# A hybrid conv/pool/conformer trunk on eight cores: forty weight blocks a layer as seven products of quarters, with contiguous weights and a third ring slot

## The diff under test

In each layer 40 of the blocks (4 for `az`, 24 merge gates `mg`, 4 for `bz`, 8 for `wo`) are no longer computed as a plain product. The 2048 x 256 block is split into four quarters (two halves of the contraction, two halves of the columns), and the tokens into two halves. `seven` forms the result from seven products of 1024 x 128 weights by 528 or 512 tokens, that is 7 x 8 x 2 = 112 matmuls of 264 or 256 tokens, where the plain block takes 2 x 16 x 3 = 96 of 352 in the first layer and 2 x 16 x 2 = 64 of 512 in the second. VectorE forms four sums of weight quarters a block (`wsum`), and four sums of activation quarters once a layer for xn (`xsum`) and once for acc (`asum`). ScalarE copies partial results from bank to bank (`copy`), and VectorE joins two of the four quarters of the result (`c12`, `c22`; in `wo` five additions into the residual).

Beside that: the host lays weights and x out so that a partition's part of a transfer is contiguous; the ring has three slots; the first block is loaded in two halves, and x's first tile as four transfers on two queues; the opening computes only its first block tile by tile; the residual is stored and reloaded as a whole; results are written in place and stored from there; DVE's wait chain of the taps has its own semaphore; the memory is laid out anew.

```diff
-    pool_w = nc.dram_tensor("pool_w", [DEPTH, 4, 256, 256], F32, kind="ExternalInput").ap()
-    w_bo = nc.dram_tensor("w_branch_out", [DEPTH, 3, E, D], F32, kind="ExternalInput").ap()
-    w_o = nc.dram_tensor("w_o", [DEPTH, D, D], F32, kind="ExternalInput").ap()
-    w_pg = nc.dram_tensor("w_ple_gate", [DEPTH, D, D], F32, kind="ExternalInput").ap()
-    w_pp = nc.dram_tensor("w_ple_proj", [DEPTH, PLE, D], F32, kind="ExternalInput").ap()
-    h_keep = nc.dram_tensor("h_keep", [6 * 128, TL], F32, kind="Internal").ap()
+    w_in = nc.dram_tensor("w_in", [DEPTH, 60, 128, 4, 8, 128], F32, kind="ExternalInput").ap()
+    pool_w = nc.dram_tensor("pool_w", [DEPTH, 4, 128, 2, 256], F32, kind="ExternalInput").ap()
+    w_bo = nc.dram_tensor("w_branch_out", [DEPTH, 3, 4, 128, 8, 512], F32, kind="ExternalInput").ap()
+    w_o = nc.dram_tensor("w_o", [DEPTH, 8, 128, 4, 8, 128], F32, kind="ExternalInput").ap()
+    w_pg = nc.dram_tensor("w_ple_gate", [DEPTH, 8, 128, 4, 8, 128], F32, kind="ExternalInput").ap()
+    w_pp = nc.dram_tensor("w_ple_proj", [DEPTH, 8, 128, 2, 256], F32, kind="ExternalInput").ap()
+    h_keep = nc.dram_tensor("h_keep", [16, 128, 1056], F32, kind="Internal").ap()
     outT = nc.dram_tensor("outT", [D, TOK], F32, kind="ExternalOutput").ap()
...
+            def main(name, src, wide=False, halves=None):
+                s = nr[0] % 3
                 nr[0] += 1
                 place[name] = s
                 order.append(name)
-                if len(order) > 2:
-                    W.wait_ge(mm_done, *left_by.get(order[-3], ()))
-                dst = ring[:, s, :, :]
-                if wide:
-                    dst = dst.rearrange("p (k a) c -> p k (a c)", a=2)
-                ring_in[s].then_inc(g.dma_start(out=dst, in_=src.rearrange("(k p) c -> p k c", p=128)), *name)
+                if len(order) > 3:
+                    left(order[-4])
+                if halves is not None:
+                    for c in range(2):
+                        half_in[halves + c].then_inc(g.dma_start(out=ring[:, s, 2 * c:2 * c + 2, :, :], in_=src[:, 2 * c:2 * c + 2, :, :]), *name)
...
             sides = []
@@ -185,24 +247,29 @@
                 place[name] = s
                 sides.append(name)
                 if len(sides) > 2:
...
+            def seven(blk, src, src_ready, ts, ts_name, LO, by):
+                Th = (TL - LO) // 2
+                n = Th // 2
+                s = place[blk]
+                ws = sm[:, NTH[blk] % 2, :, :, :]
+                a11, a12, a21, a22 = (ring[:, s, i, :, :] for i in range(4))
+                pair = {}
+                def opened(r):
+                    b = pair[r] = bank_of[blk, r] = take(2)
+                    claim(b, 2, by[r])
+                    busy.update((b, b + 1))
+                def closed(r):
+                    b = pair[r]
+                    busy.difference_update((b, b + 1))
+                    clock[0] += 1
+                    age[b] = age[b + 1] = clock[0]
+                def product(i, r, wts, rhs, ready, first):
+                    for k in range(8):
+                        ready(k)
+                        for t in range(2):
+                            mm = te.matmul(out=psa[:, pair[r] + t, 0:n], lhsT=wts[:, k, :], rhs=rhs(k, t * n), start=(first and k == 0), stop=(k == 7), skip_group_check=True)
+                    st_done.then_inc(mm, blk, i)
+                def own(kh, th):
+                    lo = LO + th * Th
+                    return (lambda k, c: src[:, 8 * kh + k, lo + c:lo + c + n]), (lambda k: W.wait_ge(src_ready[0], *src_ready[1:], 8 * kh + k))
+                def summed(i):
+                    return (lambda k, c: ts[:, i - 1, k, c:c + n]), (lambda k: W.wait_ge(dve_sum, *ts_name(i, k)))
+                W.wait_ge(ring_in[s], *blk)
+                opened("Y")
+                opened("X")
+                product(1, "Y", a11, *own(0, 0), True)
+                opened("W")
+                W.wait_ge(dve_sum, blk, 1)
+                product(2, "W", ws[:, 0, :, :], *summed(1), True)
+                opened("Z")
+                W.wait_ge(act_copy, blk, "xy")
+                W.wait_ge(dve_sum, blk, 2)
+                product(3, "Y", ws[:, 1, :, :], *summed(2), False)
+                product(4, "X", a12, *own(1, 0), False)
+                closed("X")
+                W.wait_ge(act_copy, blk, "zy")
+                W.wait_ge(dve_sum, blk, 3)
+                product(5, "Y", a21, *summed(3), False)
+                closed("Y")
+                W.wait_ge(dve_sum, blk, 4)
+                product(6, "Z", ws[:, 2, :, :], *own(1, 1), False)
+                closed("Z")
+                W.wait_ge(act_copy, blk, "wy")
+                product(7, "W", a22, *summed(4), False)
+                closed("W")
+                new_left_by[blk] = ("st", blk, 7)
+            def gate_seven(blk, l):
+                LO = R_L[l][1].lo
+                by = {"X": (act_out, "eX", blk), "W": (act_out, "eW", blk), "Z": (dve_out, "c12", blk), "Y": (dve_out, "c22", blk)}
+                seven(blk, xn, (dve_out, "xn", l), src_sums(0, (TL - LO) // 2), lambda i, k: ("xs", l, i, k // 4), LO, by)
...
+            def copy(blk, what, out, in_):
+                act_copy.then_inc(sc.activation(out=out, in_=in_, func=AF.Copy), blk, what)
...
+                def seven(blk, i0, func, free, between=None):
+                    X, Y, Z, Wr = (role(blk, r, Th) for r in "XYZW")
+                    W.wait_ge(st_done, blk, 1)
+                    copy(blk, "xy", X, Y)
+                    if NTH[blk] >= 2 and SEVEN[NTH[blk] - 2][0] != "wo":
+                        W.wait_ge(dve_out, "c12", SEVEN[NTH[blk] - 2])
+                        W.wait_ge(dve_out, "c22", SEVEN[NTH[blk] - 2])
+                    W.wait_ge(st_done, blk, 2)
+                    copy(blk, "wc", two(wc(blk)[:, 0:Th]), Wr)
+                    if between is not None:
+                        between()
+                    W.wait_ge(st_done, blk, 3)
+                    copy(blk, "zy", Z, Y)
+                    free(0)
+                    W.wait_ge(st_done, blk, 4)
+                    act_out.then_inc(sc.activation(out=two(TF(i0)[:, LO:MID]), in_=X, func=func), "eX", blk)
+                    W.wait_ge(st_done, blk, 5)
+                    copy(blk, "wy", Wr, Y)
+                    free(1)
+                    W.wait_ge(st_done, blk, 7)
+                    act_out.then_inc(sc.activation(out=two(TF(i0 + 1)[:, LO:MID]), in_=Wr, func=func), "eW", blk)
...
+            def wsum(blk, i):
+                s = place[blk]
+                ws = sm[:, NTH[blk] % 2, :, :, :]
+                a11, a12, a21, a22 = (ring[:, s, j, :, :] for j in range(4))
+                W.wait_ge(ring_in[s], *blk)
+                if NTH[blk] >= 2 and i != 3:
+                    W.wait_ge(st_done, SEVEN[NTH[blk] - 2], (2, 3, None, 6)[i - 1])
+                if i == 1:
+                    ins = v.tensor_tensor(out=ws[:, 0, :, :], in0=a21, in1=a22, op=ALU.add)
+                elif i == 2:
+                    W.wait_ge(dve_sum, blk, 1)
+                    ins = v.tensor_tensor(out=ws[:, 1, :, :], in0=ws[:, 0, :, :], in1=a11, op=ALU.subtract)
+                elif i == 3:
+                    ins = v.tensor_tensor(out=a21, in0=a11, in1=a21, op=ALU.subtract)
+                else:
+                    W.wait_ge(dve_sum, blk, 2)
+                    ins = v.tensor_tensor(out=ws[:, 2, :, :], in0=a12, in1=ws[:, 1, :, :], op=ALU.subtract)
+                dve_sum.then_inc(ins, blk, i)
...
+                def xsum(i, g):
...
+                    elif i == 2:
+                        a, b = xn[:, kt, MID:TL], xs[:, 0, ks, :]
+                        W.wait_ge(dve_sum, "xs", l, 1, g)
+                    elif i == 3:
+                        a, b = xn[:, kt, MID:TL], xn[:, ks, MID:TL]
+                    else:
+                        a, b = xn[:, kt, LO:MID], xs[:, 1, ks, :]
+                        W.wait_ge(dve_sum, "xs", l, 2, g)
...
+                def c22(blk, i0):
+                    W.wait_ge(act_copy, blk, "wy")
+                    tt(two(TF(i0 + 1)[:, MID:TL]), role(blk, "Y", Th), two(wc(blk)[:, 0:Th]), ALU.add, "c22", blk)
+                def c12(blk, i0):
+                    W.wait_ge(st_done, blk, 6)
+                    tt(two(TF(i0)[:, MID:TL]), role(blk, "Z", Th), two(wc(blk)[:, 0:Th]), ALU.add, "c12", blk)
+                def joined(blk, i0):
+                    c22(blk, i0)
+                    c12(blk, i0)
...
+                for q in range(8):
+                    blk = ("wo", l, q)
+                    oc0, oc1 = 2 * q, 2 * q + 1
+                    first = [two(hrow(o)[:, 0:Th]) for o in (oc0, oc1)]
+                    later = [two(hrow(o)[:, Th:NT]) for o in (oc0, oc1)]
+                    nxt = ("wo", l, q + 1) if q < 7 else None
+                    for i, o in enumerate((oc0, oc1)):
+                        W.wait_ge(h_in[o], l, 1)
+                        W.wait_ge(st_done, blk, 2)
```

(194 more changed lines are left out.)

699 lines of the change are left out of this document (407 added, 292 removed).

## The computation

```python
def hybrid_layer(h, ...):                                        # one of DEPTH = 2 layers
    xn = rms_norm(h, norm_g)
    proj = jnp.einsum("bsd,dc->bsc", xn, w_in)                   # D = 2048 -> 15360 columns
    a_in, a_b, a_c, a_z, b_in, b_z, c_val, c_gate, c_z, gates = jnp.split(proj, split_pts, axis=-1)
    y_a = a_b * causal_dwconv(a_c * a_in, conv_a_w) * silu(a_z)  # width 3, E = 1024 channels
    pooled = causal_multiscale_pool(b_in)                        # windows 2, 4, 8, 16
    y_b = groupwise_linear(pooled, pool_w) * pool_scale * silu(b_z)
    v = causal_dwconv(c_val * sigmoid(c_gate), conv_c_w) + conv_c_b   # width 31
    y_c = silu(layer_norm(v, ln_c_g, ln_c_b)) * silu(c_z)
    up = jnp.einsum("bsne,ned->bsnd", stack(y_a, y_b, y_c), w_branch_out)
    merged = jnp.sum(sigmoid(gates) * up, axis=2)                # gates: three of 2048 columns
    h = h + merged @ w_o
    h = h + sigmoid(h @ w_ple_gate) * (p_i @ w_ple_proj)
    return h
# x: (4, 2048, 2048) f32; after two layers: rms_norm(h, final_norm_g)
```

## The kernel as it stood

| | before |
|---|---|
| time, median of 3 runs | 2724.01 us (2721.79 to 2726.7) |
| profiled execution, its own time | 2740.17 us |
| its span, slowest core | 2738.6 us (cores 2710.2 to 2738.6) |
| mean granted TensorE clock | 0.986 of full |
| PE busy | 2608.0 us (95%), 15132 matmuls |
| PEld busy (one load for each matmul) | 1472.7 us (54%), mean 97 ns |
| DVE busy | 1363.1 us (50%) |
| ACT busy | 399.9 us (15%) |
| DMA, GpSimd's queue | 345760 packets, 188.82 MB, 55.3% of 16 engines |
| first matmul | 34.50 us after the start |

### Profiler output for the unedited kernel

How to read it: one execution, slowest core, us unless ns; L and a number is a source line. 1 busy time by engine, 2 the same in 40 slices (tenths; PEclk the granted TensorE clock), 3 DMA queues, 4 the chain that set the end, 5 groups by cost and what they waited for, 6 DMA issues and landing times.

```text
span 2738.6 us, 34459 instructions; the slowest of 8 cores (2710.2 to 2738.6 us)
## 1 busy us (share of the span) xinstructions
PE 2608.0 (95%) x15132; PEld 1472.7 (54%) x15132; DVE 1363.1 (50%) x1201; ACT 399.9 (15%) x382; POOL 213.6 (8%) x206
## 2 busy tenths in 40 slices
PE   3799999999999999999999999999999999999994
PEld 1455666666566656666666655544554444444442
DVE  2466666655665242121447676756467524221135
ACT  2200000011110230111341000110111023101111
POOL 0000000000100000001100000000100000000110
PEclk9899999999999999999999999999999999999997
DMA  7476756656555555556565666555565556555654
GB/s 166 40 65 68 72 65 77 76 70 75 66 86 75 73 95 71 69 77 89 70 109 69 76 77 77 76 75 77 71 79 80 81 74 108 77 73 75 85 70 140
DMA packets 357427, 218.68 MB, mean 80 GB/s; under 512 B 4128, under 2 KB 352288, under 8 KB 357280
## 3 DMA queue, kind: packets, MB, share of 16 engines
q0 software_dynamic: 345760, 188.82, 55.3%
q1 hardware_dynamic: 9408, 24.70, 2.8%
q10 hardware_dynamic: 2112, 2.97, 0.4%
HBM read 393.55 MB, written 11.72 MB: 148 GB/s over the span
## 4 chain that ended last, share of the span: by engine, by line
PE 88%; DMA 8%; DVE 2%; issue 1%; ACT 1%; POOL 0%; DVEq 0%; ACTq 0%; POOLq 0%; SPq 0%
PE psa L272 72%; PE psa L372 12%; DMA ring<-w_in 7%; PE psa L277 1%; PE psa L481 1%; PE psa L284 1%; DVE Tt L937 0%; ACT Tt L502 0%; DMA outT<-Tt 0%; DVE yb L864 0%; PE psa L341 0%; PE psa L409 0%; DVE h L759 0%; DVE xn L688 0%; DVE Tt L848 0%
## 5 line engine op out<-in xcount | busy, mean ns | idle before, releaser
L272 PE MATMUL psa<-xn,ring 128*128 128x352 bf16 (+2 forms) x11136 | 1903.2, 332 | 31.5 <-DMA ring<-w_in 19.0
L272 PEld LDWEIGHTS psa<-xn,ring 128*128 128x128 bf16 x11136 | 1083.0, 97 | 846.0 <-issue 44.6
L759 DVE SCALAR_TENSOR_TENSOR h<-h,par_s 128x1056 f32<-128x1056 bf16 (+1 forms) x480 | 624.0, 1300 | 13.0
L502 ACT ACTIVATE Tt<-psa 128x1056 f32<-128x1056 f32 (+2 forms) x216 | 225.0, 1042 | 1698.3 <-PE psa L272 1660.2
L372 PE MATMUL psa<-yb,ring 128*128 128x352 bf16 (+1 forms) x1920 | 343.4, 339 | 0.0
L778 DVE TENSOR_TENSOR Tt<-psa,Tt 128x1056 f32<-128x1056 f32 (+1 forms) x64 | 79.3, 1240 | 398.4 <-PE psa L372 398.4
L178 POOL DMA_DIRECT2D ring<-w_in x120 | 137.4, 1145 | 1703.2 <-PE psa L272 1301.9
L372 PEld LDWEIGHTS psa<-yb,ring 128*128 128x128 bf16 x1920 | 186.5, 97 | 153.0
L272 PE MATMUL psa<-acc,ring 128*128 128x352 bf16 (+1 forms) x1424 | 248.6, 336 | 0.2 <-DVE Tt L919 0.2
L272 PEld LDWEIGHTS psa<-acc,ring 128*128 128x128 bf16 x1424 | 138.2, 97 | 110.1 <-issue 0.6
L901 DVE TENSOR_TENSOR h<-psa,h 128x1056 f32<-128x1056 f32 (+1 forms) x32 | 39.7, 1241 | 183.9 <-PE psa L272 183.9
(11 more groups left out here) (74 smaller groups left out, 686.4 us busy)
## 6 DMA issues: line engine op xcount, KB each, us to landing
ring<-w_in POOLq DMA_DIRECT2D x120, 1024.0 KB, 11.1
ring<-w_branch_out POOLq DMA_DIRECT2D x24, 1024.0 KB, 9.2
ring<-w_o POOLq DMA_DIRECT2D x16, 1024.0 KB, 10.0
ring<-w_ple_gate POOLq DMA_DIRECT2D x16, 1024.0 KB, 10.2
outT<-Tt SPq DMA_DIRECT2D x16, 512.0 KB, 3.9
h<-xT SPq DMA_DIRECT2D x8, 724.0 KB, 24.0
h<-xT SPq DMA_DIRECT2D x6, 543.0 KB, 6.4
h_keep<-h SPq DMA_DIRECT2D x6, 543.0 KB, 8.5
```

The costliest lines, as they stand in the source:

```text
L272: mm = te.matmul(out=psa[:, b + t, 0:R.n], lhsT=lhsT, rhs=src[:, k, lo:lo + R.n], start=(k == 0), stop=(k == 15))
L502: act_out.then_inc(sc.activation(out=tiles(out, R), in_=banks(R, *group), func=func), *name)
L759: ins = v.scalar_tensor_tensor(out=d if k < 30 else V(i)[:, LO:TL], in0=src, scalar=w, in1=d, op0=ALU.mult, op1=ALU.add)
```

## Forecast, written ahead of the run

TensorE, busy for 95% of the span, was taken as the bound. From 2724 us, minus 122 (products), 16 (ring), 20 (opening) and 3 (outputs), plus 15 (new waits), gave 2578 us, range 2540 to 2650.

## Timing with the edit

The edit saved 5.8% of the run time.

The changed kernel takes 2565.28 us (median of 4 runs, 2565.16 to 2566.83) against 2723.6 us of before: a ratio of 0.9419, 95% interval 0.9403 to 0.9435, or 158 us less. Every time of a kernel in this document is the median of the executions in which neither die of the chip ran longer than the other at a lower granted clock.

What follows compares the result with a forecast made beforehand.

Steps and rivals of the forecast that it cites:

- Price of a short matmul: In the seven-product blocks: a line through busy times puts 264 tokens at about 115 ns, 256 at 112 ns.
- The block: Converted blocks: 14.6 to 12.9 us in the first layer, 14.0 to 12.6 in the second; 122 us less for forty each.
- New waits: In merge 0, some 36 us of VectorE work against 39 us of products brings short waits, 15 us added.
- the term of the products: Over all converted blocks: 122 us saved by shorter products, less 15 us for new waits, 107 us together.
- The rival: Short matmuls: 97 ns weight load no longer hides, 20 ns more each, costing 179 us, about 2757 us; chance of slower 0.05.
- The ring's term: Weight ring beyond the opening: its 19.0 us of waits mostly go with third slot and longer runs; 16 us counted.
- The opening: At the kernel's start: half a block first, contiguous, and a fast start of x may give 20 us.
- Outputs in place: At the kernel's end: writing results in place gives 3 us.
- VectorE's load: Whole kernel: sums and joins add about 345 us, roughly 1710 us busy of a span near 2580; it fits.

## Afterwards

### Why the prediction was right

**Main cause.** 80 blocks of 2048 x 256 weights are formed from seven products in place of eight. That shortens PE's stream, which is busy for 95 to 97% of the span in all versions. With every one of these blocks plain again, and all else as changed, the kernel takes 2675.5 us against 2565.3 us: 110 of the 158 us gained. The other 47 us (2722.3 to 2675.5) come with the layout, the opening and the rest of the change.

**Price of a short matmul.** The prediction drew a line through the busy times per matmul at 352 and 512 tokens and read 115 and 112 ns at 264 and 256. The timeline of the changed kernel shows 113 and 109 ns. The line was a little too high, as both of its ends were: busy time over count gave 151.8 and 218.0 ns at 352 and 512 tokens. Where PE never pauses, 352 tokens take 150 ns (113 us for 754, with all blocks plain), 264 take 112.5 ns (99 us for 880) and 512 take 215.6 ns, in this stretch of the kernel before (stretch, its length, then busy us and count, those of PE first; 1.00 is the granted clock):

```profile
2480.00:2560.00 80.00, 80.00 (x371) 35.76 (x369) 13.47 (x11) 12.42 (x12) 8.27 (x8) 1.00 0.60 78
```

A likely reason is that busy time over count also holds the tail of each run of matmuls; that was not worked out. Each of these three paces is 2.3 to 3.3 ns above its tokens at one for each cycle of 2.4 GHz (146.7, 110 and 213.3 ns), so that, as an estimate, cutting a product into more and shorter matmuls costs some 3 ns for each one more. The Trainium skill, page "TensorE: Matmul & The Clock Gate", section "Back-to-back issue gap", gives N / 2.4 + 2.5 ns for the isolated gap of one matmul; the stream of this trace agrees with that at 264 tokens (112.5 ns by either). For a stream of weight loads and matmuls the same section gives 131 ns at N = 512; the stretch above shows 215.6 ns, and the measurement decides.

**The block.** Eight blocks of a merge or of the output projection went from 173.1 to 159.2 us and from 115.5 to 101.1 us in the first layer, and from 166.3 to 154.1 and from 110.9 to 98.1 us in the second: 1.75 and 1.56 us a block. Times 40 and 40 that is 132 us. The prediction had 122, with the short matmuls priced 2 to 3 ns too high and the long ones 2 ns.

**New waits.** The prediction took 15 us for waits for sums, copies and joins, and placed them in merge 0, where VectorE is fullest. The place was wrong. Merge 0 of the first layer lost 0.3 us to waits with VectorE busy for 136 of 159 us. The waits are at the start of merge 2, which gained only 5 us in the first layer and 3 in the second where merges 0 and 1 gained 12 to 14. There the first block of seven products needs ScalarE's copy and VectorE's sums while both are still in the chain of branch C's norm; ScalarE sat 5.43 us on a Silu whose input VectorE had not made, with the copy behind it. With four of the 80 blocks plain, the first two of merge 2 in each layer, the kernel took 2551.96 us, 13.3 us less. About 6.6 us of shortening were given up for that, so the two stalls cost about 20 us in all, near the 132 - 110 = 22 us by which the blocks' gain fell short. Two numbers that missed in opposite directions, 122 for 132 and 15 for 22, made the term of the products 107 where 110 was measured. That it came so near is in part luck.

**Weight loads.** The rival, that a load of 97 ns would not hide behind a stream of 107 ns, did not come about. The loads still take 97 ns each, PEld is busy for 85.45 of 99.00 us in the first output projection, and PE has no pause there.

**Opening, ring and end.** The prediction took 20 us off for the opening, 16 for waits for the ring of weights behind it and 3 for outputs in place, 39 us in all; the run with plain blocks gives 47. The sum is 8 us short, and its parts missed by more. The ring's term was read from one execution. Its 19.0 us are those of the slowest core of a profiled execution of 2740.17 us; three of its cores had none behind the opening, and the executions behind the medians of before took 2720.3 to 2726.7 us, so most of the 19 us were not in the 2724 us from which 16 were subtracted. Contiguous weights and x alone, in the kernel before with its two slots, took these waits away (0.6 us is left on each of two cores) and 12.7 us of the time. The third slot was not needed for that; what it gives alone was not tried. The opening gave more than 20 us: on core 1, which had no such ring wait, the first product of branch C's values came at 105.2 us before, at 93.6 us with the layout alone, and at 73.1 us with all of the change but the seven products. What the other parts of the change at the opening give one by one was not tried. The prediction had no term for the rest. The stage of the norm's statistics took 8 us less in the first layer (72.9 us with the layout alone, 64.9 us with all but the seven products); two waits of PE there, 4.4 us for ScalarE and 1.7 us for VectorE, are gone, and the granted clock of the stage rose from 0.98 to 1.00. The second layer's opening gave 6 us back (30.6 to 36.8 us), with a new wait of 4.3 us for VectorE. Which part of the change causes either was not tried. Outputs in place gave nothing that can be seen, not 3 us: from the last matmul to the end it is 30.1 us before and 29.4 us after.

**VectorE's load.** Expected at 1710 us of busy time, it is 1702.1 us. A weight sum takes 0.68 to 0.69 us for 1024 elements of bf16, as the squares for branch C's norm did in the kernel before, bf16 in and out (0.69 us). The Trainium skill, page "VectorE: DVE Perf Modes", section "The perf-mode tier table (the rule you actually need)", gives `tensor_tensor` on bf16 in SBUF the double rate; this trace agrees in direction, with 0.69 us in bf16 and 1.22 us with f32 operands at the same length, which is less than double.

### What to carry to other kernels

Where PE is busy nearly all the time and VectorE only half, seven products for eight pay about what the count of columns says, less some 3 ns for every matmul more; price the block from a stretch in which PE never pauses, not from an average over the run. Then look at the first such block behind every stage whose chain runs over VectorE and ScalarE: a plain block in that place asks nothing of them, and here two a layer won 13 us. And when a wait is large on the slowest core and absent on others, compare the profiled execution's own time with the median (here 2740 against 2724 us) before the wait is subtracted from the median.

### What the runs showed of the hardware

A wait in the midst of the kernel cost more than its length. At the start of merge 2, in the first layer of the changed kernel, PE worked some 4 of 11 us, and the granted clock then was 0.50 (1.2 GHz of 2.4) for 4 us and 0.78 over the next 4; two products of 1.8 us took 3.5 and 2.8 us from start to start. So a wait of 7.1 us cost nearly 10. Filled with plain products the same stretch kept the clock at 1.00.
The second point is the sameness of the cores. In the kernel before, with only its weights and x laid out contiguously, GpSimd's queue had 29344 packets in place of 345760 for the same 188.82 MB. The waits for the ring behind the opening, which ran from none to 19 us among the eight cores of the profiled execution, fell to at most 0.6 us, and over its executions the cores lay 4 to 5 us apart in place of 9 to 12.
